# A grouped head first in the attention of a two-layer trunk

**Profile.** How to read it: one execution, slowest core, us unless ns; L and a number is a source line. 1 busy time by engine, 2 the same in 40 slices (tenths; PEclk the granted TensorE clock), 3 DMA queues, 4 the chain that set the end, 5 groups by cost and what they waited for, 6 DMA issues and landing times. The chain is left out here.

```text
span 3512.6 us, 48794 instructions
## 1 busy us (share of the span) xinstructions
PE 3331.7 (95%) x17984; PEld 2918.3 (83%) x17984; DVE 1870.6 (53%) x3307; ACT 760.3 (22%) x1172; POOL 793.6 (23%) x430
## 2 busy tenths in 40 slices
PE   7898899989899999999998988999899999999998
PEld 5896655548899999999988976555598999999998
DVE  7535576763465555555564365777616433334434
ACT  4212354441300000000032123555313000000001
POOL 1311122222132222323113111223122222222220
PEclk9998799999999999999999987999999999999998
DMA  5433444412022221222114344221311111111101
GB/s 196 125 116 113 137 129 133 118 45 79 23 89 69 70 72 60 69 74 64 50 41 139 106 120 127 64 62 46 94 45 37 38 47 39 45 41 42 42 30 54
DMA packets 306215, 271.29 MB, mean 77 GB/s; under 512 B 65778, under 2 KB 268292, under 8 KB 306100
## 3 DMA queue, kind: packets, MB, share of 16 engines
q1 hardware_dynamic: 277248, 234.28, 23.0%
q10 hardware_dynamic: 28852, 35.49, 2.8%
HBM read 221.81 MB, written 48.02 MB: 77 GB/s over the span
## 5 line engine op out<-in xcount | busy, mean ns | idle before, releaser
L1887 PE MATMUL ps<-h_hi,w_hi 128*128 128x384 f32 (+1 forms) x3072 | 1065.8, 347 | 50.7 <-DVE h_lo L1476 31.2
L1888 PE MATMUL ps<-h_lo,w_hi 128*128 128x384 f32 (+1 forms) x3072 | 1043.5, 340 | 0.0
L1889 PE MATMUL ps<-h_hi,w_lo 128*128 128x384 f32 (+1 forms) x3072 | 1042.5, 339 | 0.0
L1887 PEld LDWEIGHTS ps<-h_hi,w_hi 128*128 128x128 f32 (+1 forms) x3072 | 582.7, 190 | 70.6 <-issue 32.5
L1888 PEld LDWEIGHTS ps<-h_lo,w_hi 128*128 128x128 f32 (+1 forms) x3072 | 582.6, 190 | 11.8 <-issue 1.6
L1889 PEld LDWEIGHTS ps<-h_hi,w_lo 128*128 128x128 f32 (+1 forms) x3072 | 582.1, 189 | 3.2
L1808 DVE SCALAR_TENSOR_TENSOR x<-ps,lmod,x 128x384 f32<-128x384 f32 (+2 forms) x768 | 369.5, 512 | 331.9 <-PE ps L1889 331.8
L1846 DVE TENSOR_TENSOR wk<-ps,wk 128x384 f32<-128x384 f32 x132 | 73.5, 557 | 669.4 <-PE ps L1889 665.1
L1366 ACT ACTIVATE wk<-ps 128x384 f32<-128x384 f32 x132 | 64.7, 492 | 1482.7 <-PE ps L1889 1463.6
L1006 POOL CAST w_hi<-w_stage 128x1024 fp32r<-128x1024 f32 x120 | 125.2, 1043 | 1053.5 <-PE ps L1889 875.3
L1887 PE MATMUL ps<-act_hi,w_hi 128*128 128x384 f32 x1056 | 358.6, 340 | 0.0
(11 more groups left out here) (286 smaller groups left out, 4109.5 us busy)
## 6 DMA issues: line engine op xcount, KB each, us to landing
w_stage<-in_w_ffn_gate SPq DMA_DIRECT2D x44, 512.0 KB, 3.8
w_stage<-in_w_ffn_up SPq DMA_DIRECT2D x44, 512.0 KB, 3.7
w_stage<-in_w_ffn_down SPq DMA_DIRECT2D x44, 512.0 KB, 3.3
f_buf<-in_w_ada SPq DMA_DIRECT2D x176, 128.0 KB, 2.1
ada_buf<-in_w_ada SPq DMA_DIRECT2D x36, 512.0 KB, 5.9
s_in<-ev_p ACTq DMA_DIRECT2D x66, 192.0 KB, 2.0
w_stage<-in_w_in SPq DMA_DIRECT2D x24, 512.0 KB, 3.8
ada_w<-in_w_ada SPq DMA_DIRECT2D x4, 2048.0 KB, 17.8
```

Source lines behind the costliest of these rows:

```text
L1887: nc.tensor.matmul(out, wh, xh, start=first, stop=False)
L1888: nc.tensor.matmul(out, wh, xl, start=False, stop=False)
L1889: return nc.tensor.matmul(out, wl, xh, start=False, stop=last)
```

**Old kernel.**

| | before |
|---|---|
| median of three executions | 3508.6 us (3506.8 to 3514.02) |
| the profiled execution: time; span on the core | 3514.78 us; 3512.6 us |
| TensorE busy (PE); its weight loads (PEld) | 3331.7 us, 95%; 2918.3 us, 83% |
| VectorE (DVE); ScalarE (ACT); GpSimd (POOL) | 1870.6, 53%; 760.3, 22%; 793.6, 23% |
| mean granted TensorE clock | 0.96 of full speed |

**Computes.**

```python
# DEPTH 2, D_MODEL 1024, 128 context tokens, 1024 latent tokens, 128 cached tokens per layer
def block_attention(q, k, v, scale):            # 128-query blocks, all in float32
    s = einsum('bqhgd,bkhd->bhgqk', q, k) * scale
    p = softmax(s, axis=-1)
    return einsum('bhgqk,bkhe->bqhge', p, v)

def token_mixers(h, w_in, ..., ctx):
    cq, ckv, krope, u, gq, gk, gv = split(h @ w_in)
    q_mla = (rms_norm(cq, g_q_a) @ w_q_up)      # 6 heads of 64 + 32 rotary
    ckv = rms_norm(ckv, g_kv_a)
    gq, gk = rms_norm of each head              # grouped: 6 query, 2 key heads of 64
    # latent tokens: rotary on q_rope, krope, gq, gk; cached ckv, krope, gk, gv put before the keys
    kv = ckv_all @ w_kv_up                      # 6 heads: 64 of k_nope and 64 of v
    mla_out = block_attention(concat(q_nope, q_rope), concat(k_nope, krope_all), v_mla, 96 ** -0.5)
    fnet_out = fft2(u).real
    gqa_out = block_attention(gq, gk_all, gv_all, 64 ** -0.5)
    return concat(mla_out, fnet_out, gqa_out) @ w_out

def trunk_layer(x, mod, ...):
    h = rms_norm(x, g1) * (1 + scale1) + shift1
    x = x + gate1 * token_mixers(h, ...)
    h = rms_norm(x, g2) * (1 + scale2) + shift2
    return x + gate2 * ((silu(h @ w_gate) * (h @ w_up)) @ w_down)
```

**Modification.** A GQA head now comes first in each pair, an MLA head second. The 21 value and key products are put in a new order (KV_TILES): three value tiles, the four tiles of the keys of MLA heads 0 and 1, then the rest, with the value tile of the cached keys late. The loads of the first GQA head start when the query products are done; VectorE rounds it, and its eight maximum tiles are issued after products 9, 10, 12, 13, 15, 16, 18 and 19. The first MLA head's loads follow behind the stores of its four key tiles. The constants that attention needs are set in another order, and its tiles are placed so that those of the first GQA head do not lie on memory that the products still use. Loops and waits follow the new order of heads; the mix behind attention takes its rows in the order in which the heads end.

```diff
@@ -174,7 +174,7 @@
-K_ORDER = [3, 4, 0, 1, 2, 5, 6, 7]
+K_ORDER = [3, 4, 5, 6, 7, 0, 1, 2]
...
@@ -227,7 +227,10 @@
-V_ORDER = [0] + list(range(2, KT)) + [1]
+KV_TILES = ([("v", kt, 0) for kt in (0, 2, 3)] + [("k", 0, kg) for kg in range(KG)]
+            + [("v", kt, 0) for kt in (4, 5, 6, 7, 8, 9, 1)] + [("k", mt, kg) for mt in (1, 2) for kg in range(KG)])
+MAX_WITH = (9, 10, 12, 13, 15, 16, 18, 19)
+K_FIRST = [E_V + i for i, (kind, mt, _) in enumerate(KV_TILES) if kind == "k" and mt == 0]
...
@@ -348,13 +351,14 @@
-        qst_g, p_first, p_c = phase(0, ("qst_g", [P, T], F32), ("p_first", [P, 2 * 512], F32), ("p_c", [P, CTX], F32))
-        qst_m, mq_hi, mq_lo, mk_hi, mk_lo, mv, ga, gb, ka, kb, gv, kst_g, neg_max, part_max, p_rest, sum_n = phase(
-            EVB, ("qst_m", [P, T], F32), ("mq_hi", [P, T], F32R), ("mq_lo", [P, T], F32R),
-            ("mk_hi", [P, KEYS], F32R), ("mk_lo", [P, KEYS], F32R), ("mv", [P, KT, P], F32),
-            ("ga", [P, T], F32R), ("gb", [P, T], F32R), ("ka", [P, KEYS], F32R), ("kb", [P, KEYS], F32R),
-            ("gv", [P, KT, P], F32), ("kst_g", [P, KEYS], F32),
-            ("neg_max", [P, 16], F32), ("part_max", [P, MAX_TILES, MAX_PIECES], F32), ("p_rest", [P, PAIR_BUFS - 1, 2 * 512], F32), ("sum_n", [P, 512], F32))
+        p_last, mv = phase(0, ("p_last", [P, 2 * 512], F32), ("mv", [P, KT, P], F32))
+        (qst_g, ga, gb, ka, kb, neg_max, part_max, mk_lo, p_main, gv, qst_m, mq_hi, mq_lo, kst_g, mk_hi, sum_n,
+         p_c) = phase(
+            EVB, ("qst_g", [P, T], F32), ("ga", [P, T], F32R), ("gb", [P, T], F32R), ("ka", [P, KEYS], F32R),
+            ("kb", [P, KEYS], F32R), ("neg_max", [P, 16], F32), ("part_max", [P, MAX_TILES, MAX_PIECES], F32),
+            ("mk_lo", [P, KEYS], F32R), ("p_main", [P, PAIR_BUFS - 1, 2 * 512], F32), ("gv", [P, KT, P], F32),
+            ("qst_m", [P, T], F32), ("mq_hi", [P, T], F32R), ("mq_lo", [P, T], F32R), ("kst_g", [P, KEYS], F32),
+            ("mk_hi", [P, KEYS], F32R), ("sum_n", [P, 512], F32), ("p_c", [P, CTX], F32))
...
@@ -700,43 +704,38 @@
-                wait_ro_stored(range(R_WIN, len(R_USES)))
-                sp.wait_ge(rope_stored, (l + 1) * ROPE_STORES)
-                settle(sp)
-
-                wait_ev_stored(range(E_K + KG - EV_SLOTS, E_K + KG))
...
@@ -784,19 +783,26 @@
                         sp.dma_start(ada_buf[:, w, k:k + 2, :], w_ada_v[layer, q][:, k:k + 2, :])\
                             .then_inc(late_loaded[w], 16)
-                load_qk_mla(0)
-                wait_ev_stored(range(EVJ - EV_SLOTS, EVJ))
+                sp.wait_ge(ev_mm, l * EVJ + E_V)
+                sp.wait_ge(r_dve, (l + 1) * len(R_JOBS))
+                settle(sp)
+                load_qk_gqa(0)
+                wait_ro_stored(range(R_WIN, len(R_USES)))
+                sp.wait_ge(rope_stored, (l + 1) * ROPE_STORES)
+                settle(sp)
                 sp.wait_ge(gv_copied, (l + 1) * 16)
                 settle(sp)
                 load_v(0)
-                load_qk_gqa(0)
+                wait_ev_stored(list(range(E_QUP, E_V)) + K_FIRST)
+                load_qk_mla(0)
+                wait_ev_stored(range(EVJ - EV_SLOTS, EVJ))
                 load_ada(0, 0)
                 for m in range(STAGES):
                     load_unit(U_OUT + m, w_out_v[l, :, :, m * P:(m + 1) * P], P)
                 for hh in range(NHEADS):
                     p, half = divmod(hh, 2)
                     if p + 1 < HEADS:
@@ -974,9 +981,11 @@
-                with pool.Fori(0, HEADS) as p:
-                    lows_mla(l * NHEADS + 2 * p)
-                    lows_gqa(l * NHEADS + 2 * p + 1)
+                lows_gqa(l * NHEADS, first=True)
+                with pool.Fori(0, HEADS - 1) as p:
+                    lows_mla(l * NHEADS + 2 * p + 1)
+                    lows_gqa(l * NHEADS + 2 * p + 2)
+                lows_mla(l * NHEADS + NHEADS - 1)
@@ -1226,8 +1240,10 @@
-                        evacuate(e, ev_q, e % 4, P, GW if e < E_K else KGW, scale=MLA_SCALE if e < E_V else 1.0)
+                        evacuate(e, ev_q, e % 4, P, KGW if e >= E_V and KV_TILES[e - E_V][0] == "k" else GW, scale=MLA_SCALE if e < E_V else 1.0)
+                    if e == E_V + MAX_WITH[0]:
+                        q_again(0)
@@ -1278,6 +1294,8 @@
+                    elif mla:
+                        act.wait_ge(att_const, (l + 1) * CONSTS - 1)
@@ -1314,26 +1327,26 @@
-                            high_q(y + 1, p + half, half == 1, opens)
+                            high_q(y + 1, p + half, half == 0, opens)
-                            high_k(y + 1, p + half, half == 1)
+                            high_k(y + 1, p + half, half == 0)
-                        if not half:
-                            q_again(p)
+                        if more and half:
+                            q_again(p + 1)
-                            max_row(y + 1, half == 1)
-
-                max_row(l * NHEADS, True)
+                            max_row(y + 1, half == 0)
+
+                max_row(l * NHEADS, False)
@@ -1675,11 +1688,10 @@
                 def first_highs():
                     loaded = (l * HEADS + 1) * 32
-                    dve.wait_ge(qm_loaded, loaded)
-                    dve.wait_ge(att_const, l * CONSTS + 3)
-                    nc.vector.tensor_copy(mq_hi[:, :], qst_m[:, :]).then_inc(q_high, 1)
-                    dve.wait_ge(km_loaded, loaded)
-                    nc.vector.tensor_copy(mk_hi[:, :], kst_m[:, :]).then_inc(k_high, 1)
+                    dve.wait_ge(qg_loaded, loaded)
+                    nc.vector.tensor_copy(ga[:, :], qst_g[:, :]).then_inc(q_high, 1)
+                    dve.wait_ge(kg_loaded, loaded)
+                    nc.vector.tensor_copy(ka[:, :], kst_g[:, :]).then_inc(k_high, 1)
                 def max_tile(y, t):
@@ -1749,17 +1761,20 @@
                             max_join(y + 1)
                 dve.wait_ge(ev_mm, l * EVJ + E_V)
-                nc.vector.memset(qst_m[96:P, :], 0.0).then_inc(att_const, 1)
-                nc.vector.memset(kst_m[96:P, :], 0.0).then_inc(att_const, 1)
+                nc.vector.memset(kb[64:P, :].bitcast(F32), 0.0).then_inc(att_const, 1)
+                dve.wait_ge(att_const, l * CONSTS + 1)
+                nc.vector.memset(kb[64:65, :].bitcast(F32), 1.0).then_inc(att_const, 1)
                 dve.wait_ge(att_const, l * CONSTS + 2)
-                nc.vector.memset(kst_m[96:97, :], 1.0).then_inc(att_const, 1)
                 first_highs()
-                dve.wait_ge(ev_mm, (l + 1) * EVJ)
-                nc.vector.memset(mv[:, :, VD:VD + 1], 1.0).then_inc(att_const, 1)
-                nc.vector.memset(gv[:, :, VD:VD + 1], 1.0).then_inc(att_const, 1)
                 for t in range(MAX_TILES):
                     max_tile(l * NHEADS, t)
                 max_join(l * NHEADS)
+                dve.wait_ge(rope_stored, (l + 1) * ROPE_STORES)
+                nc.vector.memset(gv[:, :, VD:VD + 1], 1.0).then_inc(att_const, 1)
+                nc.vector.memset(qst_m[96:P, :], 0.0).then_inc(att_const, 1)
+                nc.vector.memset(kst_m[96:P, :], 0.0).then_inc(att_const, 1)
+                dve.wait_ge(att_const, l * CONSTS + 5)
+                nc.vector.memset(kst_m[96:97, :], 1.0).then_inc(att_const, 1)
                 if l == 0:
                     nc.vector.memset(silu_pad[:, :, :], 0.0).then_inc(pre_tab, 1)
                     nc.vector.tensor_reduce(mod_sel[:, :], ident[:, :].rearrange("p (g r) -> p r g", r=MOD_W)[:, 0:2, :],
@@ -1767,9 +1782,9 @@
                     dve.wait_ge(pre_tab, 6)
                     nc.vector.tensor_copy(silu_pad[:, :, 0:2], silu_c[:, :, :].rearrange("p c k -> p k c"))\
                         .then_inc(pre_tab, 1)
-                nc.vector.memset(kb[64:P, :].bitcast(F32), 0.0).then_inc(att_const, 1)
-                dve.wait_ge(att_const, l * CONSTS + 6)
-                nc.vector.memset(kb[64:65, :].bitcast(F32), 1.0).then_inc(att_const, 1)
+                for e in range(EVJ - EV_SLOTS, EVJ):
+                    dve.wait_ge(ev_stored[e % EV_SLOTS], l * EV_TOTAL[e % EV_SLOTS] + EV_AFTER[e])
+                nc.vector.memset(mv[:, :, VD:VD + 1], 1.0).then_inc(att_const, 1)
                 pair(0, first=True)
                 pair(1)
                 with dve.Fori(2, 5) as p:
@@ -2113,38 +2128,58 @@
                     if e - 2 in ROPE_TILES:
                         swap_rows(ROPE_TILES.index(e - 2))
+                def max_scores(y, half, t, ctx_of=None, after_ada=None):
+
+                    if t == 0:
+                        pe.wait_ge(q_high, y + 1)
+                        pe.wait_ge(k_high, y + 1)
+                    q, k = (mq_hi, mk_hi) if half else (ga[0:64], ka[0:64])
+                    if t == 0:
+                        nc.tensor.matmul(ps[:, MAX_BANK, MAX_W:MAX_W + CTX], q[:, 0:CTX], k[:, 0:CTX], start=True,
+                                         stop=True)
+                    qs = slice(CTX + t * P, CTX + (t + 1) * P)
```

(90 more changed lines are left out.)

**Predicted.** The prediction took TensorE to be bound by a chain of latencies before the first scores: 23 us become about 7, 16 less per layer, 32 in all. It forecast 3474 us, range 3456 to 3488.

**Effect.** Faster: a run takes 0.67% less time than it did.

| | before | after |
|---|---|---|
| median of four executions | 3508.81 us | 3487.75 us (3484.33 to 3490.24) |
| ratio to before, 95% interval | 1 | 0.9933 (0.9921 to 0.9945) |
| span of the profiled execution | 3512.6 us | 3486.6 us |
| mean granted TensorE clock | 0.96 | 0.968 |

The kernel is 21 us faster. The profiled execution of before (3514.78 us) lies 6 us over its median, so the two traces differ by 26 us; stages are compared by their own lengths, not by the whole spans. In the trace 15.4 us (first layer) and 12.4 us (second layer) are gained between the first value product and the reciprocal of the sums, with which attention ends, and some 2 us are lost elsewhere.

What follows compares the result with a forecast made beforehand.

Steps and rivals of the forecast that it cites:

- 16 us per layer: From TensorE running out of products to the first scores, 23 us were to become about 7, in each layer.
- The hole goes: TensorE's gap of some 7 us after the products, waiting for the first head's rounded query and key, was to vanish.
- add about 3.6 us to TensorE: The first grouped head's 24 maximum matmuls, placed between products, were to run at the products' pace, 31 matmuls in 4.66 us.
- TensorE's wait for the first head in mid-products: Late loads stop TensorE some 7 us in mid-products and the clock falls: 20 us lost, near 3517 us; slower 0.03.
- The clock falls again at the first head: At the first head's start, a chain over ScalarE with TensorE half idle, half clock was expected in most cases.
- The 8 us per layer: Where the clock does not fall at the first head's start, some 8 us more per layer were to come back.
- Nothing else should move: The heads were to do the same work in the other order, with no other gain or loss.
- The last pair, on which the prediction remarked: At the end of attention, the last head was to have more scores but no maxima beside it; no size given.

**Why the prediction came out as it did.**

The direction was right and so was the main cause, but the size was too large: 35 us were forecast and 21 measured. The time lies inside the stated range by a quarter of a microsecond, and that was luck: up to the first scores little more than half of the forecast gain came, 17.3 of 32 us, and some of the rest was made up by the heads behind them, where the prediction put nothing. Its sum, 16 us per layer, is also 3 us short of its forecast, and no term is named for these.

- **The hole goes: right.** Before, TensorE sat idle 6.6 us for the first head's rounded key, then ran the maxima at half clock; 22.7 us passed from the last product to the first scores. After the change 2.3 us pass.
- **That the maxima between products "add about 3.6 us to TensorE": the step that failed.** The stretch of the 21 products grew from 23.3 to 34.7 us, 11.4 more. A group of three maximum matmuls costs 0.91 us between products, not three times the 0.15 us between matmuls of one product. From the last matmul before a group to the first behind it 0.96 us pass, and 0.25 to the second, where 0.147 is the usual step. That the group's matmuls are wider, 384 columns instead of 320, explains little of it: three steps of a 384-column product make 0.53 us. Eight groups make 7.3 us. The first group came when the rounded key was not ready: 1.6 us of wait; and the clock fell to half for 6.8 us in mid-products, about 3 more. These make some 12 us, a little more than the 11.4. From the first value product to the first scores 9.05 us were gained in the first layer and 8.25 in the second, where 16 were forecast for each.
- **TensorE's wait for the first head in mid-products was named only as the way to a loss, and of some 7 us.** It came, with 1.56 us, and it brought the clock down all the same. With the groups put three products later, and nothing else changed, the wait and that fall were gone and the kernel took 3474.92 us, 12.8 less.
- **The clock falls again at the first head: right in kind, and shorter.** It was at half for 6.8 us there, against 37.5 us in one piece before. The 8 us per layer that the prediction set on a clock that does not fall there were not put to the test, since in the trace of every run it fell there.
- **"Nothing else should move": wrong.** With the overlap undone and only the new order kept, the kernel was still 8.2 us faster than before (3501.12 against 3509.34). The traces put most of it in the first pair of heads, which took 57.9 us in both layers against 60.7 and 62.5 before: a latent head in first place took 35.0 and 36.8 us, where one in second place takes 30.8, and a grouped head in first place 27.1 instead of 25.7. The last pair, on which the prediction remarked, became 3.4 us shorter in the first layer and 1.7 longer in the second.

The main cause of the measured 21 us is that the first head's loads, rounding and maxima came to lie beneath the products, 13.4 us together; a smaller part is the new order. In steps, each a run: the new order of heads and products alone 8.2 us; the first head's loads and rounding beneath the products another 8.2 (3492.97 us with the maxima left behind the products); the maxima beneath the products the last 5.2. That makes 21.6, since the runs in between were held against a slightly slower median of before. The last step is 18 us in the kernel without the wait for the key behind product 9 and the fall of the clock behind it. Not isolated by a run: how the order's share divides between heads, products and memory, and why a latent head is so much dearer in first place.

**What to carry to other kernels.**

Work that is slipped between other work must be placed where its inputs are already there: here a wait of 1.6 us in a dense stretch and the half clock that followed cost some 6 us per layer, and shifting the same work by three products took both away. Price such a group by how the engine enters and leaves it (0.91 us here), not by its matmuls alone (0.45 at the usual step). When kinds of heads alternate, look at every layer before saying which place in the order pays: here the cheap first place showed in both layers, and a gain at the last place in one alone.

**What the runs showed of the hardware.**

A single idle stretch of 1.56 us in an otherwise full stretch was followed by half clock (1.2 of 2.4 GHz) for 6.8 us, in both layers of the changed kernel; with the same work placed so that the stretch was gone, the clock stayed at 1.00 there. In the kernel that kept only the new order of heads TensorE stood idle through the whole of 380 to 385 us with 1.00 granted, and the half clock showed only in the next window of 5 us. So the length of an idle stretch alone did not tell when the clock would fall or for how long.
